# Second scan pass of a Mamba-2 mixer: the skip path joins the output as a product with the identity on the bank of the diagonal blocks

## Chip, cores and metric

The kernel runs on one core of a Trainium2 chip. The metric is the device time of that core in microseconds (us) from start to end of one launch. Engine names: TensorE (PE; its weight loads are PEld), VectorE (DVE), ScalarE (ACT), GpSimd (POOL), and SyncE (SP), which here only issues transfers.

## What is computed

One layer of a hybrid encoder on 2560 tokens (2048 + 512) of width 1024: an input projection, neighbourhood attention on half the heads, a bidirectional Mamba-2 scan on the other half, an output projection, and a gated feed-forward. Cut to the scan:

```python
cb = einsum('bclhn,bcshn->bhcls', Cc, Bc)
y_diag = einsum('bclhs,bcshp->bclhp', cb * Lmat, xdt)   # inside a chunk of 128 tokens
states = einsum('bclhn,bhcl,bclhp->bchpn', Bc, decay_states, xdt)
# prev: states carried over the chunks
y_off = einsum('bclhn,bchpn,bhcl->bclhp', Cc, prev, exp(a_cs))
y_f = ssd_scan(xs, dt_f, A_f, Bh, Ch)                # y_diag + y_off
y_b = flip(ssd_scan(flip(xs), flip(dt_b), A_b, ...)) # the same from the other end
y = y_f + y_b + D_skip[:, None] * xs
g = y * silu(z)
g = g * rsqrt(mean(g * g, over a group of 256) + EPS) * ssm_norm_w
```

## The kernel before

The kernel is a row of phases (input projection, attention, scan, output projection, feed-forward up, feed-forward down). Each phase has its own programs for the five engines and ends with a barrier of all engines, so the scan phase shares no time with its neighbours. The scan phase has two passes. The first goes backwards over the 20 chunks and leaves the states; the second, `with ExitStack() as ctx2`, goes forwards and makes the outputs. Only the second is touched.

A chunk `c` is `(i, par)` with `c = 2 * i + par`, and `par` chooses one of two buffers. Each engine works through a hand-written order, `steps`: the first and the last pair of chunks are written out, the eight pairs between run in a loop. A step has the chunk `now`, the one `after`, and the one `before`. Per step:

* TensorE, in this order: the state products of `now` into `ps_off` (L1864, L1867); mask and prefix products of quarter 0 of `after` (L1837, L1840, into `ps_r`); the C-B products of `after` (L1830); quarter 1; four diagonal products of `now`, group 0, into the bank `ps_y` (L1852); quarter 2; four diagonal products of group 1; quarter 3; the four transposes of `before` (L1876).
* ScalarE: copies of a table row (L1782) and of the C-B products (L1784); the exponentials of quarters 0 and 1 of `after` (L1790, four each); sums of squares, logarithm, exponential and scaling of `before` (L1797 to L1806); the exponentials of quarters 2 and 3.
* VectorE: the two state products times their decays, `off_f` and `off_b` (L1700, L1702); the carried state (L1705); group 0 of the decay blocks of `after`, sum and product (L1688, L1691); `off_f` plus the diagonal bank (L1712); plus `skip` (L1715); times the gate (L1720); the transposed chunk of `before` times the gain (L1725).
* GpSimd: the state's decay (L1757); `skip` = x times D_skip (L1761); `skip` plus `off_b` (L1765); group 1 of the decay blocks of `after`, sum and product (L1746, L1749).
* SyncE: loads of B and C, of the gate, and the store of a chunk.

The waits that matter here. GpSimd's L1746 waits for the exponentials of quarters 2 and 3 (`e_done[2]`, `e_done[3]`), L1765 for `off_read` (L1702), L1757 for `hf_done` (L1705 of the chunk before). The second diagonal group waits for `m_done[1]` (L1749). VectorE's L1712 waits for `y_ready`, L1715 for `skip_done` (L1765), L1705 for GpSimd's L1757. L1761 may write `skip` again when `y_sum` of the same buffer has come (L1715). The names `s_...` in the profile are the tiles of this phase; `s_ps_y` is the diagonal bank, `s_skip` the tile `skip`, `s_ident` the f32 identity.

Of the kernel before, what the change touches and what calls it, by code (L numbers as in the profile page):

```python
# [5 lines left out]
ALU = mybir.AluOpType  # L6
# [1191 lines left out]
def ssd_phase(nc, xcT, dtT, z_s, head_rows, norm_cols, tri, tri_masks, pick, ident_dram, ident_bf_dram, mixT):  # L1198
# [18 lines left out]
    with ExitStack() as ctx:  # L1217
# [5 lines left out]
        def two(name):  # L1223

            return [sem(name + "0"), sem(name + "1")]

        ident = sb("ident", [P, P])
# [7 lines left out]
        x_tok = sb("x_tok", [P, NCH, D_SSM])  # L1235
# [323 lines left out]
        with ExitStack() as ctx2:  # L1559
# [11 lines left out]
            decay = sb2("decay", [P, 2, 4, GH, P])  # L1571
            off_f = sb2("off_f", [P, 2, D_SSM])
            off_b = sb2("off_b", [P, 2, D_SSM])
            skip = sb2("skip", [P, 2, D_SSM])
# [35 lines left out]
            off_f_done = two("off_f_done")  # L1610
            skip_x = two("skip_x")
            skip_done = two("skip_done")
            y_sum = two("y_sum")
            gated = two("gated")
            sq_done = two("sq_done")
            ln_done = two("ln_done")
# [23 lines left out]
            def flat2(x):  # L1640
                return x.rearrange("p o x -> p (o x)")

            with nc.Block() as block:
# [37 lines left out]
                @block.vector  # L1681
                def _(dve):
                    def mix(i, par):

                        c = chunk(i, par)
                        dve.wait_ge(e_done[0], c + 1)
                        dve.wait_ge(e_done[1], c + 1)
                        dve.tensor_tensor(decay[:, par, 0], decay[:, par, 0], decay[:, par, 1], ALU.add).then_inc(added[0], 1)  # L1688
                        dve.wait_ge(added[0], c + 1)
                        dve.wait_ge(cb_out[par], i + 1)  # L1690
                        dve.tensor_tensor(decay[:, par, 0], decay[:, par, 0],  # L1691
                                          cb[:, par, 0].unsqueeze(1).broadcast_to([P, GH, P]), ALU.mult).then_inc(m_done[0], 1)

                    def across(i, par):

                        c = chunk(i, par)
                        dve.wait_ge(off_ready[par], i + 1)
                        dve.wait_ge(tab_done, c + 1)
                        dve.wait_ge(skip_done[par], i)
                        dve.tensor_tensor(heads(off_f[:, par]), heads(ps_off[0][:]), by_head(tab_c[:, par, E_:E_ + HEADS]),  # L1700
                                          ALU.mult).then_inc(off_f_done[par], 1)
                        dve.tensor_tensor(heads(off_b[:, par]), heads(ps_off[1][:]),  # L1702
                                          by_head(tab_c[:, par, E_ + HEADS:E_ + H2]), ALU.mult).then_inc(off_read, 1)
                        dve.wait_ge(cutf_done[par], i + 1)
                        dve.tensor_tensor(h_f[:, 1 - par], h_cut[:, par], flat2(s_f[:, bass.ds(c, 1)]), ALU.add) \  # L1705
                           .then_inc(hf_done, 1)

                    def outputs(i, par):
                        c = chunk(i, par)
                        dve.wait_ge(off_f_done[par], i + 1)  # L1710
                        dve.wait_ge(y_ready[par], i + 1)
                        dve.tensor_tensor(off_f[:, par], ps_y[par][:], off_f[:, par], ALU.add).then_inc(y_read[par], 1)  # L1712
                        dve.wait_ge(y_read[par], i + 1)
                        dve.wait_ge(skip_done[par], i + 1)
                        dve.tensor_tensor(off_f[:, par], off_f[:, par], skip[:, par], ALU.add).then_inc(y_sum[par], 1)  # L1715
                        dve.wait_ge(y_sum[par], i + 1)
                        dve.wait_ge(z_loaded[par], 16 * (i + 1))
                        if not isinstance(c, int) or c > 1:
                            dve.wait_ge(t_ready, c - 1)
                        dve.tensor_tensor(g_t[:, par], off_f[:, par], z_t[:, par], ALU.mult).then_inc(gated[par], 1)  # L1720

                    def out_turned(i, par):
                        dve.wait_ge(t_ready, chunk(i, par) + 1)
                        dve.wait_ge(g_stored[par], 16 * i)
                        dve.tensor_tensor(gT[:, par], ps_t[:], gain[:].unsqueeze(2).broadcast_to([P, KX, P]), ALU.mult) \  # L1725
                           .then_inc(t_out, 1)

                    def step(now, after, later, before):
                        across(*now)
                        if after:  # L1730
                            mix(*after)
                        outputs(*now)
                        if before:
                            out_turned(*before)

                    mix(0, 0)
                    steps(dve, step)
                    out_turned(PAIRS - 1, 1)

                @block.gpsimd  # L1740
                def _(pool):
# [10 lines left out]
                    def step(now, after, later, before):  # L1752
                        i, par = now
                        c = chunk(i, par)
                        pool.wait_ge(hf_done, c)
                        pool.wait_ge(tab_done, c + 1)
                        pool.tensor_tensor(heads(h_cut[:, par]), heads(h_f[:, par]), by_head(tab_c[:, par, CD:CD + HEADS]),  # L1757
                                           ALU.mult).then_inc(cutf_done[par], 1)
                        pool.wait_ge(const_loaded, 16 * 6)
                        pool.wait_ge(y_sum[par], i)  # L1760
                        pool.tensor_tensor(heads(skip[:, par]), heads(flat2(x_tok[:, bass.ds(c, 1)])),  # L1761
                                           by_head(rows[:, 2, 0:HEADS]), ALU.mult).then_inc(skip_x[par], 1)
                        pool.wait_ge(skip_x[par], i + 1)
                        pool.wait_ge(off_read, c + 1)
                        pool.tensor_tensor(skip[:, par], skip[:, par], off_b[:, par], ALU.add).then_inc(skip_done[par], 1)  # L1765
                        if after:
                            mix(*after)
# [55 lines left out]
                def _(pe):  # L1823
# [20 lines left out]
                    def diagonal(i, par, g):  # L1844

                        c = chunk(i, par)
                        if g == 0:
                            pe.wait_ge(y_read[par], i)
                        pe.wait_ge(m_done[g], c + 1)
                        for h in range(GH):  # L1850
                            cols = slice((g * GH + h) * HEAD, (g * GH + h + 1) * HEAD)
                            last = pe.matmul(ps_y[par][:, cols], decay[:, par, 2 * g, h], flat2(x_tok[:, bass.ds(c, 1), cols]),  # L1852
                                             start=True, stop=True)
                        if g == GROUPS - 1:
                            last.then_inc(y_ready[par], 1)

                    def across(i, par):

# [950 lines left out]
```

## Time and profile before

| | us |
|---|---|
| median of 3 runs (lowest, highest) | 3399.82 (3389.86, 3411.44) |
| the profiled execution, whole | 3394.09 |
| its span, first to last instruction | 3392.3 |
| second scan pass in it, about | 1297 to 1486 |

Over the whole span TensorE is busy for 3157.7 us (93%), VectorE 1968.5 (58%), ScalarE 1410.6 (42%), GpSimd 703.6 (21%); the mean granted clock of TensorE is 0.970 of 2.4 GHz. These shares are averages over phases with different limits. In 1297 to 1486 the busy times are VectorE 162.32, TensorE 155.75, ScalarE 138.86 and GpSimd 136.00 of 189 us.

How to read the rows further down. A row of a timeline has the start in us from the span's start, the length in us (of a run of merged instructions: from the first's start to the last's end), engine, line, operation, written tile <- read tiles, shape, count, and in brackets the time for which the engine stood idle before and what ended it. An f32 product shows as two instructions. Lengths of neighbouring instructions overlap somewhat, so distances between starts say more than lengths. A row of the table of stretches has the stretch, its length, busy time and (count) of PE, PEld, DVE, ACT and POOL, the granted clock of TensorE (1.00 is 2.4 GHz, 0.5 is 1.2 GHz), the transfers' share and GB/s.

### The profile page before, as it was taken

How to read it: one execution, taken by the hardware profiler on the slowest of the kernel's cores; microseconds unless marked ns; L12 is line 12 of the kernel's file. 1: busy time of each engine (PE TensorE's matmuls, PEld its weight loads, DVE VectorE, ACT ScalarE, POOL GpSimd, SP SyncE). 2: the span in 40 equal slices, each digit the busy share in tenths (PEclk: the TensorE clock that was granted, in tenths of full speed). 3: DMA queues.
4: the chain of work that ended last, by engine and by line, in shares of the span. 5: the costliest groups of instructions: out<-in, count | busy, mean ns of one | idle time of the engine just before them, and what ended most of it. 6: DMA issues, size and time to landing. Idle time of an engine off the chain costs nothing. (4 is left out here: it accounts for less than half of the span.)

```text
span 3392.3 us, 47727 instructions
## 1 busy us (share of the span) xinstructions
PE 3157.7 (93%) x15896; PEld 2674.9 (79%) x15896; DVE 1968.5 (58%) x3011; ACT 1410.6 (42%) x2711; POOL 703.6 (21%) x706
## 2 busy tenths in 40 slices
PE   7999999996999868869979999999999998999999
PEld 6877877774777645658868999999999997888887
DVE  3446556374666556964446555755576664555655
ACT  3334434344676536852224333432343333434443
POOL 5353534412333235832210000000000000000000
PEclk9999999998999978989989999999999998999999
DMA  8685959577333022346765545655575556566875
GB/s 275 227 295 211 332 176 347 185 249 139 80 79 76 28 81 73 93 149 211 220 212 172 159 151 162 225 157 154 154 227 175 173 175 212 211 216 241 279 243 211
DMA packets 458543, 630.37 MB, mean 186 GB/s; under 512 B 133168, under 2 KB 271968, under 8 KB 453984
## 3 DMA queue, kind: packets, MB, share of 16 engines
q1 hardware_dynamic: 431936, 522.72, 48.8%
q0 software_dynamic: 23600, 100.80, 8.4%
q10 hardware_dynamic: 2880, 5.24, 0.4%
q8 instruction: 70, 1.15, 0.1%
q14 instruction: 57, 0.47, 0.0%
HBM read 451.45 MB, written 177.75 MB: 185 GB/s over the span
## 5 line engine op out<-in xcount | busy, mean ns | idle before, releaser
L65 PE MATMUL u_acc<-u_h_hi,u_w_hi 128*128 128x448 f32 (+1 forms) x1848 | 657.1, 356 | 25.2 <-DVE u_h_lo L2378 19.9
L66 PE MATMUL u_acc<-u_h_lo,u_w_hi 128*128 128x448 f32 (+1 forms) x1848 | 656.5, 355 | 0.0
L67 PE MATMUL u_acc<-u_h_hi,u_w_lo 128*128 128x448 f32 (+1 forms) x1848 | 656.5, 355 | 0.0
L65 PEld LDWEIGHTS u_acc<-u_h_hi,u_w_hi 128*128 128x128 f32 x1848 | 347.7, 188 | 45.2 <-DVE u_w_lo L2366 22.8
L66 PEld LDWEIGHTS u_acc<-u_h_lo,u_w_hi 128*128 128x128 f32 x1848 | 347.7, 188 | 18.4
L67 PEld LDWEIGHTS u_acc<-u_h_hi,u_w_lo 128*128 128x128 f32 x1848 | 347.6, 188 | 18.4
L2622 ACT CAST d_hi<-d_raw 128x896 fp32r<-128x896 f32 (+1 forms) x231 | 224.2, 980 | 279.8 <-DMA d_raw<-hid_ops 151.2
L460 DVE TENSOR_TENSOR i_w_lo<-i_raw,i_w_hi 128x2048 fp32r<-128x2048 f32 x60 | 155.3, 2589 | 305.6 <-ACT i_w_hi L332 305.6
L2643 DVE TENSOR_TENSOR d_lo<-d_raw,d_hi 128x896 fp32r<-128x896 f32 (+1 forms) x231 | 252.0, 1133 | 113.3 <-ACT d_hi L2622 108.4
L65 PE MATMUL d_acc<-d_hi 128*128 128x512 f32 x770 | 301.8, 392 | 17.1 <-DVE d_lo L2643 12.8
L66 PE MATMUL d_acc<-d_lo,d_hi 128*128 128x512 f32 x770 | 301.3, 391 | 0.0
L67 PE MATMUL d_acc<-d_hi,d_lo 128*128 128x512 f32 x770 | 301.3, 391 | 0.0
L65 PE MATMUL i_acc<-i_w_hi,i_h_hi 128*128 128x512 f32 x640 | 257.7, 403 | 10.4 <-DVE i_ev L524 10.4
L66 PE MATMUL i_acc<-i_w_lo,i_h_hi 128*128 128x512 f32 x640 | 255.8, 400 | 0.0
L67 PE MATMUL i_acc<-i_w_hi,i_h_lo 128*128 128x512 f32 x640 | 255.7, 400 | 0.0
L2321 ACT ACTIVATE u_gate<-u_gate 128x448 f32<-128x448 f32 (+1 forms) x99 | 55.6, 562 | 401.5 <-DVE u_gate L2421 204.9
L2366 DVE TENSOR_TENSOR u_w_lo<-u_w_lo,u_w_hi 128x512 fp32r<-128x512 f32 x264 | 180.6, 685 | 50.7 <-ACT u_w_hi L2306 43.4
L65 PEld LDWEIGHTS d_acc<-d_hi 128*128 128x128 f32 x770 | 145.7, 189 | 48.4 <-DVE d_lo L2643 13.2
L1164 PE MATMUL a_ps_o<-a_probT,a_v 128*64 128x128 f32 x1024 | 148.0, 283 | 34.2 <-ACT a_probT L1066 19.6
L332 ACT CAST i_w_hi<-i_raw 128x2048 fp32r<-128x2048 f32 x60 | 114.4, 1907 | 151.0 <-PE i_acc L67 150.3
L1164 PEld LDWEIGHTS a_ps_o<-a_probT,a_v 128*64 128x64 f32 x1024 | 109.1, 138 | 85.2 <-ACT a_probT L1066 49.1
L2306 ACT CAST u_w_hi<-u_w_lo 128x512 fp32r<-128x512 f32 x264 | 152.7, 616 | 43.5 <-DMA u_w_lo<-w_ops 43.5
(265 smaller groups left out, 6072.3 us busy)
## 6 DMA issues: line engine op xcount, KB each, us to landing
u_w_lo<-w_ops SPq DMA_DIRECT2D x264, 256.0 KB, 2.9
i_raw<-w_in_dram SPq DMA_DIRECT2D x60, 1024.0 KB, 6.5
u_w_raw<-w_ffn_dram SPq DMA_DIRECT2D x198, 256.0 KB, 3.2
d_raw<-wd_ops SPq DMA_DIRECT2D x132, 256.0 KB, 5.5
d_raw<-hid_ops SPq DMA_DIRECT2D x154, 192.0 KB, 6.1
d_raw<-w_down_dram SPq DMA_DIRECT2D x99, 256.0 KB, 5.7
i_ops<-w_ffn_dram POOLq DMA_DIRECT2D x44, 512.0 KB, 6.5
w_ops<-i_ops POOLq DMA_DIRECT2D x22, 1024.0 KB, 6.3
```

The source lines that it names most:

```text
L65: pe.matmul(out, w_hi, x_hi, start=first, stop=False, skip_group_check=resumed)
L66: pe.matmul(out, w_hi, x_lo, start=False, stop=False, skip_group_check=resumed)
L67: return pe.matmul(out, w_lo, x_hi, start=False, stop=last, skip_group_check=resumed)
L332: act.copy(w_hi[:, par], raw[:, par]).then_inc(slot_hi_done[par], 1)
L460: dve.tensor_tensor(w_lo[:, par], raw[:, par], w_hi[:, par].bitcast(F32), ALU.subtract) \
L1164: last = pe.matmul(ps_o[HEAD * par:HEAD * (par + 1), c], v[:, par, c * KG + FIRST[b] + j], probT[:, a % 2, j], start=j == 0, stop=j == COU ...
L2306: act.copy(w_hi[:, n], weights(n)).then_inc(w_hi_done, 1)
L2321: act.activation(gate[:, c, 0:n], gate[:, c, 0:n], ACT.Silu).then_inc(silu_done, 1)
L2366: dve.tensor_tensor(w_lo[:, n], weights(n), w_hi[:, n].bitcast(F32), ALU.subtract) \
L2622: act.copy(hi[:, r, 0:TB + w], raw[:, r, 0:TB + w]).then_inc(hi_done, 1)
L2643: dve.tensor_tensor(lo[:, r, 0:TB + w], raw[:, r, 0:TB + w], hi[:, r, 0:TB + w].bitcast(F32), ALU.subtract) \
```

## The change

`skip` (x times D_skip plus `off_b`) no longer goes through VectorE. TensorE adds it into the bank of the diagonal blocks by a product of the f32 identity with `skip`, 128x512, right behind the second diagonal group; `y_ready` is given by that product. The product waits for `skip_done`. VectorE's L1715 and its semaphores `y_sum` go. GpSimd's wait before it writes `skip` again is for `y_ready` instead of `y_sum`. The start flag, which in before each diagonal product carries for its own columns, is set on the first of the eight only.

```diff
                         dve.tensor_tensor(off_f[:, par], ps_y[par][:], off_f[:, par], ALU.add).then_inc(y_read[par], 1)
                         dve.wait_ge(y_read[par], i + 1)
-                        dve.wait_ge(skip_done[par], i + 1)
-                        dve.tensor_tensor(off_f[:, par], off_f[:, par], skip[:, par], ALU.add).then_inc(y_sum[par], 1)
-                        dve.wait_ge(y_sum[par], i + 1)
                         dve.wait_ge(z_loaded[par], 16 * (i + 1))
...
-                        pool.wait_ge(y_sum[par], i)
+                        pool.wait_ge(y_ready[par], i)
...
-                            last = pe.matmul(ps_y[par][:, cols], decay[:, par, 2 * g, h], flat2(x_tok[:, bass.ds(c, 1), cols]),
-                                             start=True, stop=True)
+                            pe.matmul(ps_y[par][:, cols], decay[:, par, 2 * g, h], flat2(x_tok[:, bass.ds(c, 1), cols]),
+                                      start=g + h == 0, stop=True, skip_group_check=True)
                         if g == GROUPS - 1:
-                            last.then_inc(y_ready[par], 1)
+                            pe.wait_ge(skip_done[par], i + 1)
+                            pe.matmul(ps_y[par][:], ident[:], skip[:, par], start=False, stop=True, skip_group_check=True) \
+                              .then_inc(y_ready[par], 1)
```

Lines of the changed kernel are one lower from L1613 on and four lower behind the removed sum (L1712 is L1711, L1720 is L1716, L1852 is L1848); the identity product is L1852 there.

On TensorE, the second step of the pass from its first diagonal group to its transposes, before:

```order
L1852 MATMUL s_ps_y<-s_x_tok,s_decay 128x64 x4
L1837 MATMUL s_ps_r<-s_masks,s_ident_bf 128x512
L1840 MATMUL s_ps_r<-s_sums_bf,s_picks 128x128 x4
L1852 MATMUL s_ps_y<-s_x_tok,s_decay 128x64 x4
L1837 MATMUL s_ps_r<-s_masks,s_ident_bf 128x512
L1840 MATMUL s_ps_r<-s_sums_bf,s_picks 128x128 x4
L1876 MATMUL s_ps_t<-s_ident,s_g_t 128x128 x4
```

The same place in the changed kernel:

```order
L1848 MATMUL s_ps_y<-s_x_tok,s_decay 128x64 x4
L1833 MATMUL s_ps_r<-s_masks,s_ident_bf 128x512
L1836 MATMUL s_ps_r<-s_sums_bf,s_picks 128x128 x4
L1848 MATMUL s_ps_y<-s_x_tok,s_decay 128x64 x4
L1852 MATMUL s_ps_y<-s_skip,s_ident 128x512
L1833 MATMUL s_ps_r<-s_masks,s_ident_bf 128x512
L1836 MATMUL s_ps_r<-s_sums_bf,s_picks 128x128 x4
L1874 MATMUL s_ps_t<-s_ident,s_g_t 128x128 x4
```

The identity product stands between the second diagonal group and quarter 3 of the next chunk.

On VectorE, the same step from the decay blocks of the next chunk to the transposed chunk, before:

```order
L1688 TENSOR_TENSOR s_decay<-s_decay 128x512
L1691 TENSOR_TENSOR s_decay<-s_decay,s_cb 128x512
L1712 TENSOR_TENSOR s_off_f<-s_ps_y,s_off_f 128x512
L1715 TENSOR_TENSOR s_off_f<-s_off_f,s_skip 128x512
L1720 TENSOR_TENSOR s_g_t<-s_off_f,s_z_t 128x512
L1725 TENSOR_TENSOR s_gT<-s_ps_t,s_gain 128x512
```

And in the changed kernel:

```order
L1687 TENSOR_TENSOR s_decay<-s_decay 128x512
L1690 TENSOR_TENSOR s_decay<-s_decay,s_cb 128x512
L1711 TENSOR_TENSOR s_off_f<-s_ps_y,s_off_f 128x512
L1716 TENSOR_TENSOR s_g_t<-s_off_f,s_z_t 128x512
L1721 TENSOR_TENSOR s_gT<-s_ps_t,s_gain 128x512
```

One sum is gone, the rest keeps its place.

## Rows read from the trace of the kernel before

**Rows 1.** Timeline, GpSimd, first decay sum of one steady chunk

```profile
1344.29 1.27 POOL L1746 TENSOR_TENSOR s_decay<-s_decay 128x512 f32<-128x512 f32 x1 [1.84 <-ACT s_decay L1790]
```

**Rows 2.** Table of stretches: two steady steps, and the slow-clock stretch

```profile
1345.00:1362.00 17.00, 14.86 (x107) 10.81 (x105) 16.43 (x18) 13.68 (x52) 13.72 (x11) 1.00 0.32 93
1324.00:1327.60 3.60, 3.60 (x12) 2.44 (x10) 3.50 (x5) 1.73 (x8) 1.79 (x2) 0.53 0.02 5
```

**Rows 3.** Timeline, TensorE, one steady step and the start of the next

```profile
1393.21 0.66 PE L1876 MATMUL s_ps_t<-s_ident,s_g_t 128*128 128x128 f32 x4 [1.03 <-ACT s_g_t L1806]
1393.78 1.10 PE L1864 MATMUL s_ps_off<-s_h_f,s_bc 128*128 128x256 f32 x4
...
1395.58 0.38 PE L1837 MATMUL s_ps_r<-s_masks,s_ident_bf 128*128 128x512 bf16 x1
...
1399.08 1.10 PE L1852 MATMUL s_ps_y<-s_x_tok,s_decay 128*128 x8
...
1401.84 0.65 PE L1876 MATMUL s_ps_t<-s_ident,s_g_t 128*128 128x128 f32 x4 [1.11 <-ACT s_g_t L1806]
1402.32 1.03 PE L1864 MATMUL s_ps_off<-s_h_f,s_bc 128*128 128x256 f32 x4
1403.19 1.03 PE L1867 MATMUL s_ps_off<-s_h_b,s_bc 128*128 x4
```

**Rows 4.** Timeline, GpSimd, the same steady step

```profile
1395.36 1.27 POOL L1746 TENSOR_TENSOR s_decay<-s_decay 128x512 f32<-128x512 f32 x1 [1.40 <-ACT s_decay L1790]
...
1398.27 1.49 POOL L1757 TENSOR_TENSOR s_h_cut<-s_h_f,s_tab_c 128x512 f32<-128x512 f32 x1
...
1400.83 1.59 POOL L1765 TENSOR_TENSOR s_skip<-s_skip,s_off_b 128x512 f32<-128x512 f32 x1
```

**Rows 5.** Timeline, VectorE, the three output operations of one chunk

```profile
1395.33 0.68 DVE L1712 TENSOR_TENSOR s_off_f<-s_ps_y,s_off_f 128x512 f32<-128x512 f32 x1
1396.05 1.12 DVE L1715 TENSOR_TENSOR s_off_f<-s_off_f,s_skip 128x512 f32<-128x512 f32 x1
1397.21 1.64 DVE L1720 TENSOR_TENSOR s_g_t<-s_off_f,s_z_t 128x512 f32<-128x512 f32 x1
```

**Rows 6.** Timeline, TensorE, the step in the slow-clock stretch

```profile
1324.08 1.75 PE L1864 MATMUL s_ps_off<-s_h_f,s_bc 128*128 128x256 f32 x4
...
1327.32 0.55 PE L1837 MATMUL s_ps_r<-s_masks,s_ident_bf 128*128 128x512 bf16 x1
```

**Rows 7.** Timeline, last step: GpSimd's product releases TensorE; GpSimd's last sum

```profile
1473.20 1.59 POOL L1749 TENSOR_TENSOR s_decay<-s_decay,s_cb 128x512 f32<-128x512 f32 x1
...
1474.84 0.97 PEld L1852 LDWEIGHTS s_ps_y<-s_x_tok,s_decay 128*128 128x128 f32 x8 [1.96 <-POOL s_decay L1749]
...
1477.32 1.59 POOL L1765 TENSOR_TENSOR s_skip<-s_skip,s_off_b 128x512 f32<-128x512 f32 x1
```

**Rows 8.** Timeline, first step: from quarter 3 to GpSimd's next decay sum

```profile
1314.94 0.38 PE L1837 MATMUL s_ps_r<-s_masks,s_ident_bf 128*128 128x512 bf16 x1
...
1315.58 1.13 PE L1864 MATMUL s_ps_off<-s_h_f,s_bc 128*128 128x256 f32 x4
...
1317.03 1.33 POOL L1746 TENSOR_TENSOR s_decay<-s_decay 128x512 f32<-128x512 f32 x1 [2.39 <-ACT s_decay L1790]
```

**Rows 9.** Timeline, GpSimd, the first five operations of the pass

```profile
1308.36 1.27 POOL L1746 TENSOR_TENSOR s_decay<-s_decay 128x512 f32<-128x512 f32 x1 [14.87 <-ACT s_decay L1790]
...
1310.92 1.04 POOL L1757 TENSOR_TENSOR s_h_cut<-s_h_f,s_tab_c 128x512 f32<-128x512 f32 x1
...
1313.05 1.59 POOL L1765 TENSOR_TENSOR s_skip<-s_skip,s_off_b 128x512 f32<-128x512 f32 x1
```

**Rows 10.** Timeline, ScalarE, the steady step

```profile
1393.06 2.15 ACT L1790 ACTIVATE s_decay<-s_ps_r,s_tab_c 128x128 f32<-128x128 f32 x8
...
1396.96 0.37 ACT L1784 COPY s_cb<-s_ps_cb 128x256 f32<-128x256 f32 x1 [1.61 <-PE s_ps_cb L1830]
...
1401.61 2.15 ACT L1790 ACTIVATE s_decay<-s_ps_r,s_tab_c 128x128 f32<-128x128 f32 x8
```

More of the change, by code:

```diff
@@ L1612, in ssd_phase @@
             skip_done = two("skip_done")
-            y_sum = two("y_sum")
             gated = two("gated")
```

## The prediction

> **What bounds the kernel now.** I read the profile in this order: the page for the place of the second scan pass in the span; the table of stretches for the balance of the engines inside it; the timeline of one step of the pass, engine by engine, for what ends each wait; and the first and last step, where the pattern differs. Only the second pass is touched. It runs between barriers, so whatever it gains or loses goes into the total one to one.
>
> In the steady part a step (one 128-token chunk) takes 8.51 us: GpSimd's L1746 starts at 1344.29 and, six steps later, at 1395.36 [rows 1, 4]. In 17 us there VectorE is busy 16.43, TensorE 14.86, ScalarE 13.68, GpSimd 13.72 [rows 2]. VectorE is the one without a gap, so it sets the pace. TensorE waits once a step: 1.11 us before the transposes of the chunk before, for ScalarE's normalised rows [rows 3]. GpSimd waits once too, 1.40 us before L1746, for the last exponentials [rows 4].
>
> **What goes.** VectorE's L1715. Its length of 1.12 us isn't the price; the distance is. From L1712 to L1720 it is 1.88 us; from L1712 to L1715, which has the same kind of wait between, 0.72 [rows 5]. Without L1715, L1720 stands 0.72 behind L1712, so 1.16 us goes. VectorE alone could then do a step in 8.51 - 1.16 = 7.35 us. One semaphore pair less costs nothing that a row shows, beside the phase's barrier.
>
> **What comes.** Twenty f32 products of 128x512 with the identity on TensorE. No row has this shape. Nearest is L1864: two f32 products of 256 columns, 512 columns in all, and the next group starts 0.87 us later (1402.32 to 1403.19) [rows 3]. Upwards, the clock is 0.53 in one stretch of 3.6 us [rows 2], where the same would take 0.87 / 0.53 = 1.6. Downwards, the transposes by the same identity, also 512 columns of f32, take 0.57 (1393.21 to 1393.78) [rows 3]. I take 0.87, because the new product is an ordinary f32 matmul like L1864 and no transpose. The other changes on TensorE (the start flag only on the first of eight products) move no instruction and I cost them at nothing; they hide behind nothing, there is simply no added work. TensorE's own work per step is 8.63 - 1.11 = 7.52 us [rows 3], with the product 8.39. That is still less than 8.51: by its own work TensorE would not be the bound.
>
> **What is moved: a wait.** Before, GpSimd's sum L1765 was awaited by VectorE, late in the step. Now TensorE, which works in order, waits for it behind the second diagonal group. When that group ends at 1400.18 for one chunk, GpSimd's L1765 of the same chunk hasn't begun; it starts at 1400.83 and ends at 1402.42 [rows 3, 4]. So TensorE will stand. Behind it are queued the product, the mask and prefix products of quarter 3 of the next chunk (L1837, L1840), the transposes of the chunk before and the state products of the next. The one that hurts is quarter 3: ScalarE needs it for its last four exponentials, GpSimd's L1746 needs those, and GpSimd does L1746, L1749, L1757, L1761, L1765 in that order. The next L1765 is what TensorE waits for next. A ring closes that didn't exist before.
>
> Round the ring, from the end of one L1765: GpSimd to TensorE 0.05 us (L1749 ends 1474.79, weights load at 1474.84) [rows 7]; product 0.87; from L1837 over L1840 and four exponentials to the start of L1746 2.09 (1314.94 to 1317.03) [rows 8]; GpSimd's five operations 6.28 (1308.36 to 1314.64) [rows 9]. Sum 9.29 us a step.
>
> The last term is a choice. In the steady part the same five take 7.06 (1395.36 to 1402.42) [rows 4]. The difference is mutual blocking: L1757 takes 1.04 in the first step and 1.49 in the steady part, and the operations of VectorE beside L1746 to L1757 (L1715, L1720, both with two inputs in SBUF) end about 0.54 after a GpSimd operation ends (L1746 ends 1396.63, L1715 ends 1397.17) [rows 4, 5, 9]. In the ring the product ends at about 1.1 us, L1712 and L1720 follow at a distance of 0.72, and VectorE is done with L1720 by 2.6 us, before L1746 starts at 3.01, so L1746 to L1757 run unblocked, as in the first step, and only L1705 meets L1761 and L1765, as it does there (L1765 takes 1.59). Hence 6.28.
>
> The Trainium skill, SBUF — State Buffer, section "SBUF: two separate sides", says that a VectorE operation with two SBUF inputs and a GpSimd operation that reads SBUF exclude each other for the whole instruction. By that rule the loser's extra time depends only on overlap, which favours the 6.28; a fixed slowdown of GpSimd would favour the 7.06. The rows just named fit the rule.
>
> Covers in the ring: the state products start at 2.13 us and end near 4.1, L1702 (awaited by L1765) ends near 5.4, and L1765 starts at 7.7. The transposes start at 1.56 and their rows are ready at 0.67 (below, 9.96 - 9.29). A second ring runs over ScalarE. From the end of L1765 to L1837 0.92; to the transposes 0.64 (1314.94 to 1315.58, where the state products stand in that place) [rows 8]; to L1864 0.57 and to L1837 1.80 (1393.78 to 1395.58) [rows 3]; to ScalarE's L1784 1.38; to the last eight exponentials 4.65 (1396.96 to 1401.61); their 2.15 [rows 10], and 0.15 to GpSimd (1395.21 to 1395.36) [rows 4, 10]. That is 12.26 for the L1746 after next, 3.01 + 9.25. So ScalarE would allow 9.25, and 9.29 stands with 0.04 of room.
>
> **The sum.** From the end of the first L1765 (1314.64) to the end of the last (1478.91) are 19 steps and 164.27 us now [rows 7, 9]. After: 19 x 9.29 = 176.5, plus 1.44 for one stretch at the lower clock (L1864 to L1837 3.24 us, against 1.80 in the steady part) [rows 3, 6], 177.9. Added: 13.7. At the end the last L1720 comes 0.72 behind a VectorE sum that waits for L1765, before as after; the product comes between, 0.05 and 1.03 long (as L1864 in rows 3), less the direct hand-over, so 1.0 more. Together +14.7 us. The profiled execution has a span of 3392.3 and took 3394.09; its span should become 3407.0. The median of the runs is 3399.82, 5.7 above that execution; I put the difference on it: 3414.5.
>
> **Rivals.** First, TensorE's wait is harmless, and the step falls to TensorE's own 8.39: 19 x -0.12 = -2.3, +1.0 at the end, 3398.5. For it: every engine by itself has room. It decides by one number: GpSimd must be without work for no more than 8.51 - 6.28 = 2.23 us, where I have 3.01, so product and hand-over would have to cost 0.14 instead of 0.92. Even a product at 0.57 gives 8.99 a step, +9. This is the not-slower case; VectorE's 7.35 (-22 us) can't be had, since TensorE bars it.
>
> Second, the blocking between VectorE and GpSimd doesn't go away, and GpSimd keeps its 7.06: 10.07 a step, +29.5, 3429. For it: this is what the steady steps show. Against: its cause, L1715 and L1720 beside L1746 to L1757, goes.
>
> Third, the clock of TensorE. It is 1.00 in the steady part and 0.53 in 1324.00:1327.60, where TensorE hadn't stopped at all [rows 2], so what went before counts. If each step had such a stretch on the ring, 19 x 1.44 = 27 more, 3442; slower by more than 1%. Against: TensorE's share of work rises from 7.52 of 8.51 (0.88) to 8.39 of 9.29 (0.90), and the wait of about 0.9 is no longer than today's 1.11. The Trainium skill, TensorE: Matmul & The Clock Gate, "What's actually happening", says that the throttled state is the default and activity releases it; by it a share that doesn't fall keeps the clock. The steady rows agree, the stretch at 1324 shows it isn't certain.
>
> **Chances.** The ring at 9 to 9.7 us a step 0.66 (own range: unblocked L1765 at 1.26 and a product at 0.57 give 8.66 a step, +2.7 us; halfway to the blocked 7.06 gives +22: 3402 to 3422); harmless 0.12; blocked 0.14; clock 0.08. The three runs of before lie 3389.86 to 3411.44, so a median may be some 5 us off either way. For 8 in 10 the range takes most of the harmless and blocked cases: 3399 to 3431. A measurement of this kernel can tell about 1% (34 us) from no change. Faster by over 1%: 0.02, nothing found gives it. Slower by over 1%: 0.08, the clock case and part of the blocked one. Within: 0.90.
>
> **What would show it.** Right: no VectorE operation between L1711 and L1716 of the changed kernel; TensorE's longest wait is before the identity product and ends with GpSimd's sum; steps of 9.3 us; GpSimd idle about 3.0 before its first decay operation, whose five take 6.3; VectorE waiting about 2 us a step. Wrong: steps of 8.4 to 8.5 with TensorE without a gap (first rival); GpSimd's operations still 1.5 long (second); granted clock under 1.00 inside the loop (third); a product whose start-to-start is far from 0.87.

## The result

| | us | runs |
|---|---|---|
| before, median | 3399.82 | 9 |
| changed, median (lowest, highest) | 3425.82 (3417.81, 3440.76) | 9 |
| ratio, 95% interval | 1.006 (1.0036 to 1.0083) | |
| span of the profiled execution, before | 3392.3 | 1 |
| span of the profiled execution, changed | 3427.3 | 1 |

The changed kernel is slower: by the ratio some 20 us (12 to 28), by the medians 26. Timed again later beside the kernel before, the ratio was 1.007 (1.0036 to 1.0105). Of the 35.0 us between the two spans, 33 lie in the second scan pass. The changed kernel's trace is 4.4 us later at the end of its first GpSimd sum (1319.03 against 1314.64) and makes 2.5 us of that good behind the pass; nothing there was changed, and such amounts come and go between executions.

The profile after: the table of stretches for the 19 steps from the end of the first to the end of the last sum of skip and `off_b`, then a stretch of waiting and one at the lower clock (columns as in rows 2).

```profile
1319.00:1515.30 196.30, 177.35 (x1010) 119.96 (x1009) 125.74 (x151) 128.76 (x484) 116.44 (x96) 0.88 0.24 71
1359.60:1361.10 1.50, 0.00 (x0) 0.00 (x0) 1.50 (x2) 1.40 (x6) 1.50 (x1) 1.00 0.00 0
1370.00:1376.40 6.40, 5.83 (x16) 3.48 (x17) 3.83 (x5) 3.40 (x12) 1.78 (x2) 0.50 0.01 3
```

The same 19 steps before:

```profile
1314.60:1478.90 164.30, 141.42 (x974) 103.12 (x973) 155.28 (x171) 127.27 (x483) 129.90 (x96) 0.99 0.29 85
```

So 164.3 us became 196.3. VectorE went from 95% of the time to 64%. TensorE waits through 1359.60:1361.10 while GpSimd works. And the mean granted clock fell from 0.99 to 0.88: with the two levels 1.0 and 0.5 that is 2 x 0.12 x 196.3 = 47 us of the pass at the lower one, against about 4 before.

GpSimd's timeline of the changed kernel, one step at full clock and the next with a stretch at the lower clock. It answers to rows 4.

```profile
1359.53 1.60 POOL L1761 TENSOR_TENSOR s_skip<-s_skip,s_off_b 128x512 f32<-128x512 f32 x1
1364.23 1.27 POOL L1742 TENSOR_TENSOR s_decay<-s_decay 128x512 f32<-128x512 f32 x1 [3.10 <-ACT s_decay L1786]
1365.57 1.27 POOL L1745 TENSOR_TENSOR s_decay<-s_decay,s_cb 128x512 f32<-128x512 f32 x1
1366.80 1.04 POOL L1753 TENSOR_TENSOR s_h_cut<-s_h_f,s_tab_c 128x512 f32<-128x512 f32 x1
1367.80 1.04 POOL L1757 TENSOR_TENSOR s_skip<-s_x_tok,s_rows 128x512 f32<-128x512 f32 x1
1368.92 1.59 POOL L1761 TENSOR_TENSOR s_skip<-s_skip,s_off_b 128x512 f32<-128x512 f32 x1
1374.99 1.26 POOL L1742 TENSOR_TENSOR s_decay<-s_decay 128x512 f32<-128x512 f32 x1 [4.48 <-ACT s_decay L1786]
```

The five operations take 1370.51 - 1364.23 = 6.28 us, the idle time before is 3.10, together 9.38. In the next step the idle time is 4.48. Of the 19 steps 5 have an idle time of about 3.1 and a length of 9.4 to 9.5, the first has 3.46 and 9.75, 13 have 4.0 to 4.5 and 10.3 to 10.9.

TensorE's timeline of the same place (it answers to rows 3 and 6):

```profile
1358.49 1.10 PE L1848 MATMUL s_ps_y<-s_x_tok,s_decay 128*128 x8
1361.18 1.12 PE L1852 MATMUL s_ps_y<-s_skip,s_ident 128*128 128x512 f32 x2 [1.58 <-POOL s_skip L1761]
1362.14 0.38 PE L1833 MATMUL s_ps_r<-s_masks,s_ident_bf 128*128 128x512 bf16 x1
...
1368.50 1.10 PE L1848 MATMUL s_ps_y<-s_x_tok,s_decay 128*128 x8
1370.57 2.08 PE L1852 MATMUL s_ps_y<-s_skip,s_ident 128*128 128x512 f32 x2 [0.96 <-POOL s_skip L1761]
1372.44 0.63 PE L1833 MATMUL s_ps_r<-s_masks,s_ident_bf 128*128 128x512 bf16 x1
```

TensorE waits 1.58 us for GpSimd's sum (1361.13), starts 0.05 later, and the next group starts 0.96 behind the product's start. One step on, in the stretch at the lower clock, the same distance is 1.87 us, and all of it stands in front of quarter 3.

The lower clock costs time in two ways. The granted clock in small stretches shows nine stretches at the lower level within the 19 steps, each beginning during a wait of TensorE for skip or less than 2 us behind one. In 6 of the 13 long steps the stretch lies over GpSimd's idle time, as above. In the other 7 that idle time passes at the full clock, and TensorE does not wait for skip at all: the stretch was in the step before, it held up the state products and with them the C-B products, and ScalarE comes late. The stretch 1393.80:1397.20 and GpSimd's idle time in the step behind it, then rows of that step:

```profile
1393.80:1397.20 3.40, 3.40 (x11) 2.86 (x10) 1.49 (x3) 1.23 (x5) 2.01 (x2) 0.50 0.16 51
1401.40:1405.80 4.40, 4.21 (x26) 2.98 (x25) 3.37 (x5) 4.30 (x17) 0.00 (x0) 1.00 0.00 0
```

```profile
1398.87 0.37 ACT L1780 COPY s_cb<-s_ps_cb 128x256 f32<-128x256 f32 x1 [3.84 <-PE s_ps_cb L1826]
1401.93 1.08 PE L1852 MATMUL s_ps_y<-s_skip,s_ident 128*128 128x512 f32 x2
1403.52 2.16 ACT L1786 ACTIVATE s_decay<-s_ps_r,s_tab_c 128x128 f32<-128x128 f32 x8
1405.82 1.27 POOL L1742 TENSOR_TENSOR s_decay<-s_decay 128x512 f32<-128x512 f32 x1 [4.42 <-ACT s_decay L1786]
```

ScalarE waits 3.84 us for the C-B products. From its copy to the last exponentials it takes 1403.52 - 1398.87 = 4.65 us, the prediction's term, and GpSimd starts at 1405.82, after 4.42 us without work, though TensorE lost nothing to the lower clock in that time.

The end of the pass: the last sum ends at 1515.25, and the gate product follows 2.01 us later, where it was 0.83.

```profile
1513.66 1.59 POOL L1761 TENSOR_TENSOR s_skip<-s_skip,s_off_b 128x512 f32<-128x512 f32 x1
1515.30 1.13 PE L1852 MATMUL s_ps_y<-s_skip,s_ident 128*128 128x512 f32 x2 [2.54 <-POOL s_skip L1761]
1516.53 0.69 DVE L1711 TENSOR_TENSOR s_off_f<-s_ps_y,s_off_f 128x512 f32<-128x512 f32 x1 [2.40 <-PE s_ps_y L1852]
1517.26 0.69 DVE L1716 TENSOR_TENSOR s_g_t<-s_off_f,s_z_t 128x512 f32<-128x512 f32 x1
```

### The profile page after: what moved, and what is told of

Read it like the earlier page. It is cut to its first block and busy times, and to the rows that moved or that the text cites. A ratio compares the mean times of both kernels' runs of the same rounds, so it can differ in the third digit from the quotient of the medians.

```text
span 3427.3 us, 47767 instructions
## 1 busy us (share of the span) xinstructions
PE 3194.5 (93%) x15936; PEld 2691.9 (79%) x15936; DVE 1939.4 (57%) x2991; ACT 1412.9 (41%) x2711; POOL 689.1 (20%) x706
```

## The experiments

Two questions: is it the ring over GpSimd, and what do the stretches at the lower clock belong to? Single executions of the kernel before lie between 3383 and 3437 us, while the steps repeat within a trace to some hundredths of a us. So each verdict rests on one trace of the pass; the ratios of the totals stand in the table at the end of this section, and they are too wide to confirm differences of a few us. "At full clock" means steps that the lower clock does not lengthen, neither over GpSimd's idle time nor from the step before.

**Twice the product.**

```diff
                             pe.wait_ge(skip_done[par], i + 1)
+                            pe.matmul(ps_y[par][:], ident[:], skip[:, par], start=False, stop=True, skip_group_check=True)
                             pe.matmul(ps_y[par][:], ident[:], skip[:, par], start=False, stop=True, skip_group_check=True) \
                               .then_inc(y_ready[par], 1)
```

> The changed kernel with the identity product twice (skip enters the output twice). Ring theory: each product stands in the ring with 0.87 us, so the steps at full clock go from 9.4 to 10.3 us and GpSimd's idle time from 3.1 to 4.0; 19 steps 16 us more than the changed kernel at the same clock. Rival, the product is partly hidden: less than 0.5 us a step.

Measured: steps of 10.25 and 10.33 us by turns, GpSimd idle 3.96. That is 0.86 us more than 9.43 for each, the whole product. The distance from its start to the next matmul:

```profile
1444.66 1.12 PE L1852 MATMUL s_ps_y<-s_skip,s_ident 128*128 128x512 f32 x2 [1.04 <-POOL s_skip L1761]
1445.62 0.59 PE L1853 MATMUL s_ps_y<-s_skip,s_ident 128*128 128x512 f32 x1
```

The 19 steps took 199.6 us, only 3.3 more than the changed kernel's, since this trace had less of the lower clock (mean 0.97). So the expected 16 us show at full clock alone.

**The product alone.** The kernel before with the identity product of the chunk's x, which is always there, and the start flags of the changed kernel.

```diff
                         if g == GROUPS - 1:
-                            last.then_inc(y_ready[par], 1)
+                            pe.matmul(ps_y[par][:], ident[:], flat2(x_tok[:, bass.ds(c, 1)]), start=False, stop=True,
+                                      skip_group_check=True).then_inc(y_ready[par], 1)
```

> The kernel before plus the identity product, but of the chunk's x tile, which is always ready, so without a wait; VectorE's sum stays (the output has x added once more). Work theory: TensorE's own step is 8.39, VectorE still sets 8.51: 19 steps within 3 us of 164, TensorE's idle time before the transposes falls from 1.11 to about 0.2. The product shows 0.87 us from its start to the next group. Rival, the product costs by itself: step 9 or more.

```profile
1307.10:1471.10 164.00, 159.32 (x1015) 109.08 (x1014) 155.07 (x171) 127.71 (x484) 130.10 (x96) 0.99 0.29 85
```

19 steps in 164.0 us, as without it. TensorE took it into its waiting time. The product costs nothing as work.

**The wait alone**, as it is, and with four bf16 products in front of it.

```diff
                             last.then_inc(y_ready[par], 1)
+                            pe.wait_ge(skip_done[par], i + 1)
```

> The kernel before, where TensorE waits for skip behind the second diagonal group but has no product; VectorE's sum stays. Ring theory: the ring is there without the product's 0.87 us. GpSimd idle before its decay sum 2.1 us (0.05 + 2.09), and the five operations take 6.3 to 7.1, as VectorE's sum and gate product come beside them again: step 8.5 to 9.2 us at full clock, 19 steps 163 to 175 us, 0 to 11 above before, more by stretches at the lower clock. Rival, the wait is what matters and the product nothing: step 9.3 or more.

> TensorE's wait for skip without the product, VectorE's sum kept, and the four bf16 products in front of the wait that kept the clock steady before. It gives the price of the wait alone at full clock. The ring over two steps (0.05, quarter 3 0.64, transposes 0.57, state products and quarter 0 1.80, 1.38, 4.65, 2.15, 0.15, GpSimd 6.3 to 6.7) sums to 17.7 to 18.1, a step of 8.84 to 9.05 us, 19 steps 168 to 173 us. Rival, the wait alone is free once the clock is steady: 8.5.

```profile
1309.10:1501.20 192.10, 164.50 (x973) 117.30 (x973) 141.34 (x171) 128.69 (x485) 119.57 (x96) 0.85 0.25 73
```

```profile
1314.90:1489.60 174.70, 156.89 (x1052) 108.42 (x1051) 158.64 (x171) 128.36 (x484) 128.38 (x96) 1.00 0.27 80
```

The wait alone costs nearly as much as the whole change, 192.1 us. More than half of that is the clock (0.85), as the second row shows: with the clock held it is 174.7. In the loop of that kernel no step is free of the lower clock: the shorter steps of 9.26 have an idle time of 2.59 us, all of it at the lower clock, and the longer ones take up to 11.2. With the clock held (the second row) a step is 9.07 or 9.27 us. GpSimd there:

```profile
1409.25 1.57 POOL L1746 TENSOR_TENSOR s_decay<-s_decay 128x512 f32<-128x512 f32 x1 [2.15 <-ACT s_decay L1790]
...
1414.58 1.59 POOL L1765 TENSOR_TENSOR s_skip<-s_skip,s_off_b 128x512 f32<-128x512 f32 x1
1418.34 1.75 POOL L1746 TENSOR_TENSOR s_decay<-s_decay 128x512 f32<-128x512 f32 x1 [2.17 <-ACT s_decay L1790]
```

Idle 2.15, as 0.05 + 2.09 gives, and 6.92 for the five operations (1409.25 to 1416.17), since VectorE's sum is beside them again. The ring over one step, 9.1 to 9.3, decides; the expectation of 8.84 to 9.05 a step and 168 to 173 us in all missed, because it gave the five operations 6.3 to 6.7 us where they take 6.92 to 7.10. At full clock the wait is worth +0.65 us a step and the product, less the blocking that goes with VectorE's sum, only +0.26 more.

**The wait filled.** The changed kernel with the same four bf16 products ahead of its wait.

```diff
+                            pe.wait_ge(y_read[1 - par], i + par)
+                            for _ in range(4):
+                                pe.matmul(ps_y[1 - par][:], ident_bf[:], masks[:, 0].unsqueeze(1).broadcast_to([P, GH, P]),
+                                          start=True, stop=True)
                             pe.wait_ge(skip_done[par], i + 1)
```

> The changed kernel with four bf16 products of 128x512 (0.21 us each) in front of the wait for skip, into the other diagonal bank, whose content is no longer needed. Theory that waiting lets the clock fall: TensorE is busy through most of the 1.0 to 1.7 us before the identity product, the granted clock is 1.00 through nearly the whole pass, all steps are 9.4 us, the 19 steps take 178 to 182 us instead of 196, total about 15 us above before instead of the changed kernel's 20 to 26. Rival, the stretches at the lower clock come from something else (the long f32 product, the position): they stay, 19 steps at 192 us or more.

```profile
1309.80:1490.00 180.20, 174.86 (x1090) 114.18 (x1088) 131.99 (x151) 129.31 (x484) 116.42 (x95) 1.00 0.27 77
```

TensorE has 80 more products to do and the pass is 16 us shorter: 180.2 us. No step has the lower clock any more; GpSimd's idle time is 3.10 in all but the first, the steps are 9.38 to 9.47. This separates the two parts of the loss, by one trace of each kernel: 180.2 - 164.3 = 15.9 is the ring (and one first step of 10.62), 196.3 - 180.2 = 16.1 is the clock. The totals go the same way, 0.3% above before where the changed kernel is 0.6%, though their intervals overlap.

**The product behind quarter 3**, so that the next chunk's exponentials don't stand behind the wait. `join` holds the wait for skip, the identity product and `y_ready`, which `diagonal` then lacks.

```diff
                             prefixes(*after, 3)
+                        join(*now)
                         if before:
                             turn(*before)
```

> The changed kernel with the wait for skip and the identity product moved behind quarter 3 of the next chunk. Ring theory: GpSimd's decay sum is no longer held by the product, so its idle time before it falls from 3.1 or 4.4 us to under 2.2; the step falls from 9.4 and 10.7 us to TensorE's own 8.4 to 8.7, the 19 steps from 196 to 160 to 166 us, the total to within 5 us of before. Rival, the product itself or the clock costs the time wherever it stands: 19 steps stay over 175 us and the total 10 us or more above before.

```profile
1309.80:1485.80 176.00, 162.42 (x1010) 112.31 (x1009) 134.04 (x151) 127.52 (x484) 120.42 (x96) 0.96 0.27 79
```

The pass takes 176.0 us, 20 less than in the changed kernel, and the total is that of before (1.0004). But the expectation of 160 to 166 us missed, and 176.0 is just over the bound that the rival had named: the steps at full clock are 8.93 and 9.03, not 8.4 to 8.7, GpSimd's idle time is 2.2 to 2.6, and the mean clock of 0.96 costs some 5 us more. Closing quarter 3's ring leaves a longer one, over two steps: product, transposes, state products, C-B products, all four quarters of ScalarE, GpSimd's five operations, product. With the terms of the prediction it is 0.92 + 0.57 + 1.80 + 1.38 + 4.65 + 2.15 + 0.15 + 6.28 = 17.9, or 8.95 a step, where 8.98 was measured. The sum was made after the run; no run opens this ring by itself.

**VectorE's sum left out**, no product, no wait.

> The kernel before with VectorE's sum of skip left out and nothing in its place (the skip path and the backward scan do not reach the output). It shows what the relief of VectorE is worth without product and wait. If VectorE alone bounds the steady step, it falls from 8.51 to about 7.6 to 7.9 us (then TensorE's 7.52 and its hand-over decide), 19 steps 145 to 152 us, total 12 to 19 us below before. Rival, GpSimd and ScalarE are as near a bound: step 8.2 or more, total within 6 us of before.

```profile
1307.50:1469.90 162.40, 139.85 (x974) 102.29 (x973) 146.83 (x153) 127.57 (x484) 121.54 (x95) 0.99 0.30 86
```

The rival held. Steps of 8.46 and 8.57 us, as before: taking the sum from VectorE is worth nothing. TensorE still waits 1.03 and 1.11 us before the transposes:

```profile
1401.58 0.66 PE L1873 MATMUL s_ps_t<-s_ident,s_g_t 128*128 128x128 f32 x4 [1.03 <-ACT s_g_t L1803]
...
1410.21 0.65 PE L1873 MATMUL s_ps_t<-s_ident,s_g_t 128*128 128x128 f32 x4 [1.11 <-ACT s_g_t L1803]
```

That wait is part of another ring, of TensorE and ScalarE: transposes, state products, C-B products, ScalarE's copy, exponentials, norm, transposes. By rows of before: 0.57 + 1.80 [rows 3], 1.38, 0.27 + 2.01 to ScalarE's L1797, 2.47 to the end of L1806 (1399.24 to 1401.71), and 0.13 to L1876 at 1401.84: 8.63, the distance of the two transposes there (8.40 and 8.63 by turns, 8.51 on average). These are distances on one unbroken line, so they must add up to it; what they show is that each link follows the one before and no other engine's wait ends last on the way. The ScalarE rows of before that were not in rows 10:

```profile
1397.23 2.18 ACT L1790 ACTIVATE s_decay<-s_ps_r,s_tab_c 128x128 f32<-128x128 f32 x8
1399.24 0.48 ACT L1797 ACTIVATE s_junk<-s_g_t 128x256 f32<-128x256 f32 x1
...
1400.80 0.91 ACT L1806 ACTIVATE s_g_t<-s_g_t,s_rstd 128x256 f32<-128x256 f32 x2
```

**The transposes one step later**, to open that ring; in the kernel before, and with the sum left out.

```diff
                             prefixes(*after, 0)
                             products(*after)
+                        if not (isinstance(now[0], int) and now[0] == 0):
+                            turn(now[0] - 1, now[1])
+                        if after:
                             prefixes(*after, 1)
...
-                        if before:
-                            turn(*before)
```

> The kernel before with the transposes of a chunk moved one step later on TensorE, behind the C-B products of the next step, so that TensorE does not wait for ScalarE's normalised rows in front of the state products. Theory that before's 8.51 us are a ring of TensorE and ScalarE (transposes, state products, C-B products, exponentials, norm, transposes): TensorE's 1.1 us of waiting there goes, and VectorE's work and its blocking with GpSimd decide: step 8.3 to 8.5, 19 steps 158 to 164 us. Rival, VectorE alone sets 8.51: no change at all, 164.

> As m8, and VectorE's sum of skip left out (the skip path and the backward scan do not reach the output). With the sum left out alone the step stayed at 8.52. If the ring of TensorE and ScalarE was what held it, opening it lets the step fall to 7.9 to 8.2 us, 19 steps 150 to 157 us. Rival, something else holds 8.5: step stays within 0.1.

The first took 162.2 us with 0.97 of the clock; its steps at full clock are 8.20 and 8.39 to 8.68 by turns, 8.36 on average, where before had 8.47 and 8.55. So opening the ring gives 0.15 us a step, which fits it as the bound of 8.51 with others close behind: TensorE now waits 0.3 to 0.9 us a step for VectorE's carried state (L1705), and in most steps 0.2 to 0.6 for the load of B and C. The second missed its expectation of 150 to 157 us. It had 7.97 and 9.16 by turns (163.4 us, clock 0.91), 8.57 on average, and each pair holds a stretch at the lower clock, most of it in the shorter step, whose delay shows in the next. No pair in the loop is free of it, so what VectorE's relief is worth with that ring open stays unmeasured. In the total the first can't be told from before (1.0000), and the second, which leaves out part of the layer, only just (0.9966, up to 0.9998).

**The product in the next step**, behind the C-B products, with the transposes; ScalarE waits for the last diagonal product instead.

```diff
                             products(*after)
+                        if before:
+                            join(*before)
+                        if not (isinstance(now[0], int) and now[0] == 0):
+                            turn(now[0] - 1, now[1])
...
-                        act.wait_ge(y_ready[par], i)
+                        act.wait_ge(diag_done[par], i)
```

> The changed kernel with product and wait moved into the next step behind the C-B products, together with the transposes, and ScalarE's wait set on the last diagonal product instead. Nothing waits behind the product for long, as skip is ready by then. Theory: TensorE's own 8.39 us a step decide, 8.4 to 8.7, clock steady, 19 steps 160 to 166 us, total 3 below to 3 above before. Rival, the later output delays VectorE's state sums and GpSimd, another ring: step 9 or more.

```profile
1305.40:1476.00 170.60, 153.47 (x1003) 106.67 (x1002) 123.52 (x151) 129.50 (x481) 124.50 (x95) 1.00 0.28 82
```

Steps of 8.8 to 9.2 with a steady clock, 170.6 us, so the expectation of 160 to 166 missed. It is the rival's mechanism, at a slightly smaller price than the 9 or more that it had named. The waits of this kernel (who waited for whom: total, times, longest, in us, 1330 to 1470):

```profile
DVE s_off_f L1712 <- PE s_ps_y L1856: 33.7, 15, 3.1
...
POOL s_skip L1762 <- DVE s_off_b L1702: 18.1, 16, 2.5
```

VectorE waits for the late product in front of the next chunk's two state products, GpSimd waits for those.

**The sum on GpSimd**: one more sum there, `skip + off_f`, and VectorE adds the result to the diagonal bank in one operation.

```diff
+                        pool.wait_ge(skip_b[par], i + 1)
+                        pool.tensor_tensor(skip[:, par], skip[:, par], off_f[:, par], ALU.add).then_inc(skip_done[par], 1)
...
-                        dve.tensor_tensor(off_f[:, par], ps_y[par][:], off_f[:, par], ALU.add).then_inc(y_read[par], 1)
+                        dve.tensor_tensor(off_f[:, par], ps_y[par][:], skip[:, par], ALU.add).then_inc(y_read[par], 1)
```

> No product; the three terms off_f, off_b and skip are summed by GpSimd (one more 128x512 sum, about 1.26 us), and VectorE adds the result to the diagonal bank in one operation. If GpSimd's operations run unblocked (6.28 + 1.26 = 7.54 a step) and its idle time stays near 0.5 to 1.4, the step is 8.0 to 8.9 us: total between 10 us below and 8 above before. GpSimd's sums now gate VectorE, not TensorE, so no lower clock. Rival, the sum on GpSimd is blocked by VectorE and blocks it: step 9 or more, total 10 us above.

```profile
1361.12 1.52 POOL L1746 TENSOR_TENSOR s_decay<-s_decay,s_cb 128x512 f32<-128x512 f32 x1 [0.16 <-POOL s_decay L1743]
1362.60 1.04 POOL L1754 TENSOR_TENSOR s_h_cut<-s_h_f,s_tab_c 128x512 f32<-128x512 f32 x1
1363.61 1.04 POOL L1758 TENSOR_TENSOR s_skip<-s_x_tok,s_rows 128x512 f32<-128x512 f32 x1
1364.72 1.60 POOL L1762 TENSOR_TENSOR s_skip<-s_skip,s_off_b 128x512 f32<-128x512 f32 x1
1366.39 1.60 POOL L1764 TENSOR_TENSOR s_skip<-s_skip,s_off_f 128x512 f32<-128x512 f32 x1
1367.95 1.72 POOL L1743 TENSOR_TENSOR s_decay<-s_decay 128x512 f32<-128x512 f32 x1
```

GpSimd works without a gap, 8.70 us a step: it is the bound, with four of its six operations at 1.5 to 1.7. The step is in the expected range of 8.0 to 8.9; that the clock would not fall was wrong. In the second half of the pass it fell (10 us a step), 176.9 us in all. No gain.

**The changed kernel once more.**

> The changed kernel once more, for a second trace. The ring fixes the steps at full clock: 9.4 us, GpSimd idle 3.1 us before its decay sum, in every trace. The stretches at the lower clock depend on how TensorE's waits fall, so their sum may differ from the first trace's 48 us within the 19 steps, but if they belong to the waiting before the product they are there again: more than 20 us, 19 steps 185 to 202 us. Rival, the first trace was an exception: under 7 us at the lower clock, 19 steps about 180.

```profile
1320.30:1515.80 195.50, 176.47 (x1006) 120.00 (x1005) 124.49 (x151) 128.28 (x483) 116.34 (x95) 0.88 0.25 71
```

The same steps at full clock, 9.40 to 9.54, and the same share of the lower clock: 2 x 0.12 x 195.5 = 47 us. It belongs to this kernel.

| kernel | 19 steps, us | clock | step at full clock | ratio to before, 95% |
|---|---|---|---|---|
| before | 164.3 | 0.99 | 8.51 | |
| changed | 196.2 | 0.88 | 9.43 | 1.006 (1.0036, 1.0083) |
| changed, again | 195.5 | 0.88 | 9.46 | 1.007 (1.0036, 1.0105) |
| two products | 199.6 | 0.97 | 10.29 | 1.0081 (1.0037, 1.0126) |
| product alone | 164.0 | 0.99 | 8.52 | 0.997 (0.9933, 1.0008) |
| wait alone | 192.1 | 0.85 | none | 1.0042 (1.0008, 1.0077) |
| wait alone, filled | 174.7 | 1.00 | 9.17 | 1.0031 (0.9999, 1.0062) |
| wait filled | 180.2 | 1.00 | 9.42 | 1.003 (1.0005, 1.0055) |
| product behind quarter 3 | 176.0 | 0.96 | 8.98 | 1.0004 (0.9974, 1.0034) |
| sum left out | 162.4 | 0.99 | 8.52 | 1.0023 (0.9991, 1.0055) |
| transposes later | 162.2 | 0.97 | 8.36 | 1.0 (0.9974, 1.0026) |
| the same, sum left out | 163.4 | 0.91 | none | 0.9966 (0.9933, 0.9998) |
| product in the next step | 170.6 | 1.00 | 8.95 | 1.0011 (0.9981, 1.0042) |
| sum on GpSimd | 176.9 | 0.91 | 8.70 | 1.0004 (0.9976, 1.0033) |

No kernel that computes the whole layer is measurably faster than before. The pass is 5% of the kernel, and a step shorter by 0.2 us is 4 us in 3400.

## Why the prediction was right or wrong

**The side and the ring: right.** It named slower, the wait as the cause, and the round: 0.05, 0.87, 2.09, 6.28, together 9.29 us. Measured 0.05, 0.96, 2.09 (1362.14 to 1364.23) and 6.28, together 9.38. With the wait filled the steps are 9.39 and 9.46 by turns, as GpSimd's second operation starts 1.34 or 1.43 us behind its first. The choice of 6.28 over 7.06 held to the hundredth, and for the reason given: L1745 and L1753 take 1.27 and 1.04 once VectorE's two-input operations are out of their way. That agrees with the mutual exclusion which the Trainium skill states in SBUF — State Buffer, section "SBUF: two separate sides". The sum on GpSimd shows the other side (1.5 to 1.7 again).

**The end: right.** 1.18 us instead of 1.0.

**The clock: the term that was too small.** The sum had one stretch at the lower clock, for 1.44 us. The trace has nine, and 13 steps of 10.3 to 10.9 us instead of 9.4. It is the whole difference: 19 x 9.43 = 179.2 is close to the 177.9 of the sum, and 196.2 - 179.2 = 17.0 us come on top, 1.9 for each stretch. The third rival had the mechanism and nearly the price for a step that is hit directly (GpSimd idle for 4.48 instead of 3.10, 1.38 more). What neither the sum nor the rival had is that a stretch also lengthens the step behind it, by 0.8 to 1.5 us in 7 of them: the prediction itself had found the second ring, over ScalarE, with only 0.04 us of room, so a delay of the state products passes through. I gave the rival 0.08, because TensorE's share of work would rise and its wait, about 0.9 us, would be no longer than the 1.11 of before. The share did hold (177.35 of 196.30 is 0.90) and did not protect the clock. The wait did not: 11 of the 19 steps have one, 0.68 to 1.73 long and 1.58 in six of them, and 8 have none. The sign of being wrong that the prediction had named for this rival, a granted clock under 1.00 inside the loop, was there. Of the 35.0 us between the two spans, 31.9 are in the 19 steps and 1.2 in the tail.

**The forecast number.** 3414.5 was 11 us under the median, and 3425.8 lies above the 3402 to 3422 that the prediction gave to its main case alone. The whole range, 3399 to 3431, reached for the blocked case (+29.5), which didn't occur, and so covered the clock's 17 us for another reason. That part is luck. The move stayed within 1%, as the 0.90 had it: 0.6% by the ratio, 0.8% by the medians.

**"VectorE sets the pace": wrong.** It came from VectorE's 16.43 of 17 us [rows 2] and from finding no gap. But a VectorE operation that is held up beside one of GpSimd counts as busy: L1688 is 1.75 us long beside L1765 and 0.69 in the clear. The first row is of before, the second of the wait alone:

```profile
1401.22 1.75 DVE L1688 TENSOR_TENSOR s_decay<-s_decay 128x512 f32<-128x512 f32 x1
1408.68 0.69 DVE L1688 TENSOR_TENSOR s_decay<-s_decay 128x512 f32<-128x512 f32 x1 [1.61 <-ACT s_decay L1790]
```

Leaving a VectorE operation out changed nothing. What fits all runs as the bound is the ring of TensorE and ScalarE, in which no engine is full; opening it took 0.15 us off the step. The prediction had most of its terms, for the ScalarE ring of the changed kernel, and didn't close them for the kernel before. The forecast was spared, since the new ring is longer than either. The first rival was not: with a harmless wait the step would have stayed at 8.5, as with the product alone (8.52), and not have fallen to TensorE's own 8.39.

**Left open.** What exactly lets the clock fall. Filling the wait ended it in both pairs (0.88 to 1.00, 0.85 to 1.00), so in these two kernels it belongs to TensorE's waiting at that place. But such a wait alone doesn't bring it: with two products behind it the clock stays at 1.00 through 14 steps in a row, each with a wait of 0.95 to 1.05 us, after two early falls; before has 1.03 or 1.11 in each steady step at 1.00. And the kernels with the sum on GpSimd and with the later transposes fell to 0.91, 0.97 and 0.91 without that wait. How the waits must fall for it, these runs don't say.

## What to carry to other kernels

A wait on an in-order engine costs what is queued behind it, not its length: follow the queue until it comes back to the instruction that releases the wait, add up the round, and compare it with the step as it is. Do the same for the kernel before; an engine that shows 97% busy may be blocked rather than working, and the test is to leave one of its operations out. Where two rings are nearly as long (9.29 and 9.25 us here), a disturbance on either comes through in full. An addition hidden in TensorE's idle time is free (0 us for 20 products here) as long as its operands are ready, and a slow engine's result should be joined where nothing that this engine needs stands behind it.

## What the runs showed of the hardware

* Useless work can shorten a pass. Eighty bf16 products of 128x512 in front of the wait took 16 us off the changed kernel's pass and 17 off the one with the wait alone, by keeping TensorE at 2.4 GHz. The waits before the product that they filled were 0.7 to 1.7 us long, in 11 of 19 steps. The Trainium skill, TensorE: Matmul & The Clock Gate, section "A second HAM failure mode: psum-queue depth-cycling", tells of frequent short idle times between groups of matmuls that make the clock swing between its levels; the traces agree in the changed kernel, with 47 of 196 us at the lower level, but waits of 1.0 to 1.1 us in every step of before left the clock at 1.00.
* An f32 product of 128x512 takes 0.91 to 0.97 us from its start to the next group at 2.4 GHz, and 1.87 at 1.2 GHz; 0.87 had been read from two products of 256 columns. In front of a second product of its kind the distance is 0.86.
* A VectorE and a GpSimd operation of 128x512 f32 that run beside each other, VectorE's with two inputs in SBUF, lengthen one another, and the profile shows the lost time as work on both sides: VectorE's L1688 takes 1.75 us instead of 0.69 and ends 0.55 behind GpSimd's L1765, and GpSimd's cut of the state takes 1.49 (L1757) in the steady steps of before and 1.04 (L1753) in the changed kernel.
